# Tables of use sums kept for each half of the uses, in an eight-core PEER block

**Profile.** How to read it: one execution, slowest core, us unless ns; L and a number is a source line. 1 busy time by engine, 2 the same in 40 slices (tenths; PEclk the granted TensorE clock), 3 DMA queues, 4 the chain that set the end, 5 groups by cost and what they waited for, 6 DMA issues and landing times.

```text
span 779.2 us, 7861 instructions; the slowest of 8 cores (774.6 to 779.2 us)
## 1 busy us (share of the span) xinstructions
PE 613.7 (79%) x2908; PEld 318.2 (41%) x2908; DVE 308.4 (40%) x810; ACT 185.8 (24%) x492; POOL 194.9 (25%) x137
## 2 busy tenths in 40 slices
PE   3999969898899999979779555463554897899865
PEld 1544523333456653434225444352441342464311
DVE  3011010111002120111749998669999438243111
ACT  0110100111222011002105999940870000000001
POOL 3000000000000000000315478549584533324400
PEclk9999987999999999999965755555565999999998
DMA  8999999999999999999999999999999999999991
GB/s 267 337 343 345 332 339 338 334 346 340 346 338 338 341 339 340 345 337 339 345 336 339 340 335 336 341 343 329 344 330 346 329 342 336 337 327 338 340 336 63
DMA packets 37065, 257.11 MB, mean 330 GB/s; under 512 B 5372, under 2 KB 5500, under 8 KB 6012
## 3 DMA queue, kind: packets, MB, share of 16 engines
q1 hardware_dynamic: 18514, 132.29, 50.0%
q0 software_dynamic: 18432, 124.05, 46.8%
q10 hardware_dynamic: 80, 0.26, 0.2%
HBM read 266.24 MB, written 0.52 MB: 342 GB/s over the span
## 4 chain that ended last, share of the span: by engine, by line
DMA 41%; PE 34%; ACT 11%; DVE 10%; issue 2%; SPq 1%; POOL 0%; POOLq 0%; ACTq 0%
DMA w_raw<-weights 24%; DMA raw_slots<-peer_v,v_idx 16%; PE ps_g L942 11%; PE ps_g L928 7%; ACT dist L483 5%; DVE raw_slots L846 4%; PE ps_g L1183 4%; ACT ob L490 3%; PE ps_t L952 3%; DVE z_slot L846 2%; PE ps_x L1002 2%; PE ps_s L982 2%; ACT oa L486 2%; DVE ps_x L714 1%; SPq L270 1%
## 5 line engine op out<-in xcount | busy, mean ns | idle before, releaser
L942 PE MATMUL ps_g<-w_raw,op 128*64 128x512 f32 x512 | 127.8, 627 | 20.9 <-DMA w_raw<-weights 19.7
L321 POOL DMA_INDIRECT z_slot<-peer_u,idx x18 | 34.1, 1896 | 396.8 <-DVE idx L698 365.1
L846 DVE SCALAR_TENSOR_TENSOR raw_slots<-raw_slots,n 128x2048 f32<-128x2048 f32 x41 | 92.5, 2287 | 8.3 <-DMA raw_slots<-peer_u,idx 8.2
L1183 PE MATMUL ps_g<-raw_slots,foldc 128*64 128x512 f32 x320 | 75.9, 610 | 19.9 <-DMA raw_slots<-peer_v,v_idx 18.4
L321 POOL DMA_INDIRECT raw_slots<-peer_u,idx x41 | 77.7, 1896 | 20.2 <-issue 11.5
L942 PEld LDWEIGHTS ps_g<-w_raw,op 128*64 128x64 f32 x512 | 34.4, 141 | 82.8 <-issue 54.0
L928 PE MATMUL ps_g<-w_raw,xg 128*128 128x512 f32 x128 | 58.1, 614 | 12.0 <-DMA w_raw<-weights 12.0
L326 POOL DMA_INDIRECT raw_slots<-peer_v,v_idx x40 | 42.9, 1073 | 72.8 <-PE ps_g L1183 50.5
L952 PEld LDWEIGHTS ps_t<-cst,ysb 128*128 128x128 f32 x304 | 38.4, 198 | 33.2 <-issue 30.8
L1183 PEld LDWEIGHTS ps_g<-raw_slots,foldc 128*64 128x64 f32 x320 | 21.0, 138 | 67.2 <-issue 33.5
L942 PE MATMUL ps_g<-w_raw,hgd 128*64 128x512 f32 x128 | 36.8, 701 | 14.3 <-DMA w_raw<-weights 14.1
(11 more groups left out here) (204 smaller groups left out, 767.8 us busy)
## 6 DMA issues: line engine op xcount, KB each, us to landing
w_raw<-weights SPq DMA_DIRECT2D x120, 1024.0 KB, 33.0
memf<-mem_f SPq DMA_DIRECT2D x1, 2048.0 KB, 36.8
x_fm<-x_win SPq DMA_DIRECT2D x1, 1024.0 KB, 7.3
poolw<-pool_w SPq DMA_DIRECT2D x1, 1024.0 KB, 27.4
keyf<-keys SPq DMA_DIRECT2D x1, 1024.0 KB, 28.1
raw_slots<-peer_u,idx POOLq DMA_INDIRECT x41
raw_slots<-peer_v,v_idx POOLq DMA_INDIRECT x40
z_slot<-peer_u,idx POOLq DMA_INDIRECT x18, 21.3
```

What stands on the lines that cost most here:

```text
L321: pool.indirect_dma_start(slot[n % SLOTS], None, peer_u, bass.IndirectOffsetOnAxis(ap=idx[:, i, k:k + 1], axis=0)).then_inc(rows_in[n % SL ...
L846: dve.scalar_tensor_tensor(rows, rows, 1.0, n3[:, :], ALU.mult, ALU.mult, accum_out=dots[:, i, k:k + 1]).then_inc(dot_ok, 1)
L942: ins = pe.matmul(bank[half, :], a, w, start=j == 0 and n < 2, stop=last and n >= 2)
L1183: ins = pe.matmul(ps_g[b][s * TOK:(s + 1) * TOK, :], foldc[:, i, k], slot[m % SLOTS][:, c * COLS:(c + 1) * COLS], start=False, stop=n == T ...
```

**Starting point.**

| | before |
|---|---|
| time, median of 3 runs | 780.28 us (778.95 to 780.66) |
| the profiled execution's own time | 781.03 us |
| its span, first to last instruction, slowest core | 779.2 us (cores 774.6 to 779.2) |
| TensorE matmul busy | 613.7 us (79%) |
| VectorE busy | 308.4 us (40%) |
| ScalarE busy | 185.8 us (24%) |
| GpSimd busy | 194.9 us (25%) |
| DMA | 257.11 MB, mean 330 GB/s |
| chain that ended last | DMA 41%, TensorE 34%, ScalarE 11%, VectorE 10% |

**Reference program.**

```python
def peer_experts(n, idx, gates, u_table, v_table):
    ...
    def block(args):
        xb, ib, gb = args
        ue = jnp.take(u_table, ib, axis=0)
        a = jax.nn.gelu(jnp.einsum('td,thkd->thk', xb, ue), approximate=False)
        a = a * gb.astype(xb.dtype)
        ve = jnp.take(v_table, ib, axis=0)
        return jnp.einsum('thk,thkd->td', a, ve)
```

**Modification.** The table of sums becomes two: `tab[:, 0]` for the uses of tiles 0 to 31, `tab_late` for tiles 32 to 63. VectorE (`use_tables`) joins them: where each half has exactly one use of an expert, the other half's sum is added to its own; elsewhere each half keeps its own sum. A mask of the joined entries (`cross`) stays in SBUF, and `late_table` uses it to add the early coefficients to the late table, so the second lookups of the last 32 tiles read one table instead of two. An expert with three or four uses can now have a pair found within a half.

```diff
--- before.py
+++ after.py
@@ -34,6 +34,7 @@
 LOWEST = -3.4e38
 
 
+
 ONE = 16384
 FOUR = 4
 SETS = TILES // FOUR
@@ -160,6 +161,8 @@
     r_row = at("r_row", [P, M], F32, r_r)
     tab = at("tab", [P, 2, P], F32, r_r)
     tab2 = at("tab2", [P, P], F32, region(4 * P))
+    tab_late = at("tab_late", [P, P], F32, region(4 * P))
+    cross = at("cross", [P, P], F32, region(4 * P))
     iota = at("iota", [P, P], F32, region(4 * P))
     pcol = at("pcol", [P, 2], F32, region(32))
 
@@ -241,6 +244,7 @@
             sem("dot_ok"), sem("gate_ok"), sem("gelu_ok"), sem("add_ok"), sem("fc_ok"))
         iota_ok, nab_ok, dist_ok, oa_ok1, ob_ok, at_ps, oat_ok, ob_used = (
             sem("iota_ok"), sem("nab_ok"), sem("dist_ok"), sem("oa_ok1"), sem("ob_ok"), sem("at_ps"), sem("oat_ok"), sem("ob_used"))
+        sums_ok, use_ok, late_ok = sem("sums_ok"), sem("use_ok"), sem("late_ok")
         tab_ok, lk_ps, lk_ok, vix_ok, gone_ok = sem("tab_ok"), sem("lk_ps"), sem("lk_ok"), sem("vix_ok"), sem("gone_ok")
         ob1_ok, cb_ok, cb_used, cd_ok, cd_used, c2_ps, c2_ok = (
             sem("ob1_ok"), sem("cb_ok"), sem("cb_used"), sem("cd_ok"), sem("cd_used"), sem("c2_ps"), sem("c2_ok"))
@@ -523,7 +527,8 @@
                     gelu_gate(0)
             turned(SETS - 1)
             act.wait_ge(ob_used, TILES)
-            act.activation(tab[:, 0], ps_s[:, 0:P], ACT.Copy).then_inc(tab_ok, 1)
+            act.activation(tab[:, 0], ps_s[:, 0:P], ACT.Copy).then_inc(sums_ok, 1)
+            act.activation(tab_late[:, :], ps_s[:, P:2 * P], ACT.Copy).then_inc(sums_ok, 1)
             gelu_gate(1)
             for s in range(SETS // 2):
                 gone_sums(s)
@@ -531,8 +536,6 @@
             act.activation(tab[:, 1], ps_t[0][:, 0:P], ACT.Copy).then_inc(tab_ok, 1)
             gelu_gate(2)
             gelu_gate(3)
-            act.wait_ge(cd_used, HALF)
-            act.activation(tab2[:, :], ps_t[1][:, 0:P], ACT.Copy).then_inc(tab_ok, 1)
 
             act.activation(fsum[:, 6:7], cst[:, C_ONE:C_ONE + 1], ACT.Sqrt)
             for b in range(2):
@@ -706,6 +709,26 @@
                 link(dve.tensor_scalar(pcol[:, 1:2], pcol[:, 0:1], float(ONE), None, ALU.add))
                 link(dve.tensor_scalar(own[:, :], iota[:, 0:TILES], float(P), pcol[:, 1:2], ALU.mult, ALU.add))
                 dve.tensor_scalar(below[:, :], own[:, :], -1.0, None, ALU.mult).then_inc(iota_ok, 1)
+
+            def use_tables():
+
+                dve.wait_ge(sums_ok, 2)
+                early, late = tab[:, 0], tab_late[:, :]
+                one_early, one_late = tab[:, 1], tab2[:, :]
+                dve.scalar_tensor_tensor(one_early, early, float(2 * ONE) - 0.5, early, ALU.is_lt, ALU.mult)
+                link(dve.scalar_tensor_tensor(one_late, late, float(2 * ONE) - 0.5, late, ALU.is_lt, ALU.mult))
+                link(dve.scalar_tensor_tensor(cross[:, :], one_early, 0.5, one_late, ALU.is_gt, ALU.mult))
+                dve.tensor_tensor(tab[:, 0], early, cross[:, :], ALU.add)
+                link(dve.scalar_tensor_tensor(one_early, one_late, 0.5, one_early, ALU.is_gt, ALU.mult))
+                link(dve.tensor_tensor(tab_late[:, :], late, one_early, ALU.add))
+                dve.sem_inc(use_ok, 1)
+
+            def late_table():
+
+                dve.wait_ge(tab_ok, 1)
+                dve.wait_ge(cd_used, HALF)
+                link(dve.scalar_tensor_tensor(cross[:, :], cross[:, :], 0.5, tab[:, 1], ALU.is_gt, ALU.mult))
+                dve.tensor_tensor(tab2[:, :], ps_t[1][:, 0:P], cross[:, :], ALU.add).then_inc(late_ok, 1)
 
             def lookup(n):
 
@@ -847,6 +870,8 @@
                                          accum_out=dots[:, i, k:k + 1]).then_inc(dot_ok, 1)
                 if i in (1, 2) and k == 12:
                     coefficients(i - 1)
+                if n == 32:
+                    use_tables()
                 if 32 <= n < 43:
                     for m in range(3 * (n - 32), min(HALF, 3 * (n - 32) + 3)):
                         lookup(m)
@@ -881,6 +906,7 @@
             seconds(7)
             for n in range(HALF + TOPK, TILES):
                 gone_sum(n)
+            late_table()
             for s in range(SETS // 2, SETS):
                 seconds(s)
 
@@ -1117,13 +1143,16 @@
                 ins.then_inc(at_ps, 1)
                 for n in uses:
                     pe.wait_ge(ob_ok, n + 1)
-                    pe.matmul(ps_s[:, 0:P], oa[:, n], ob[:, s % 2, n % FOUR], start=n == 0, stop=n == TILES - 1).then_inc(ob_used, 1)
+                    late = n // HALF * P
+                    pe.matmul(ps_s[:, late:late + P], oa[:, n], ob[:, s % 2, n % FOUR], start=n % HALF == 0,
+                              stop=n % HALF == HALF - 1).then_inc(ob_used, 1)
 
             def lookups(s):
                 if s >= 2:
                     pe.wait_ge(lk_ok, FOUR * (s - 1))
+                table = tab[:, 0] if s < SETS // 2 else tab_late[:, :]
                 for n in range(FOUR * s, FOUR * s + FOUR):
-                    ins = pe.matmul(ps_x[s % 2][:, n % FOUR * P:n % FOUR * P + P], oat[:, n], tab[:, 0], start=True, stop=True)
+                    ins = pe.matmul(ps_x[s % 2][:, n % FOUR * P:n % FOUR * P + P], oat[:, n], table, start=True, stop=True)
                 ins.then_inc(lk_ps, 1)
 
             def gone_table(i):
@@ -1139,26 +1168,23 @@
             def second_lookups(s):
                 if s >= 2:
                     pe.wait_ge(c2_ok, s - 1)
-
-                early = s < SETS // 2
                 if s == SETS // 2:
-                    pe.wait_ge(tab_ok, 3)
+                    pe.wait_ge(late_ok, 1)
+                table = tab[:, 1] if s < SETS // 2 else tab2[:, :]
                 for n in range(FOUR * s, FOUR * s + FOUR):
                     at_key = second_ps[s % 2][:, n % FOUR * P:n % FOUR * P + P]
-                    ins = pe.matmul(at_key, oat[:, n], tab[:, 1], start=True, stop=early)
-                    if not early:
-                        ins = pe.matmul(at_key, oat[:, n], tab2[:, :], start=False, stop=True)
+                    ins = pe.matmul(at_key, oat[:, n], table, start=True, stop=True)
                 ins.then_inc(c2_ps, 1)
 
             pe.wait_ge(oat_ok, SETS)
-            pe.wait_ge(tab_ok, 1)
+            pe.wait_ge(use_ok, 1)
             for s in range(SETS // 2):
                 lookups(s)
             gone_table(0)
             gone_table(1)
             for s in range(SETS // 2, SETS // 2 + 2):
                 lookups(s)
-            pe.wait_ge(tab_ok, 2)
+            pe.wait_ge(tab_ok, 1)
             for s in range(2):
                 second_lookups(s)
             for n in range(TILES):
```

**After the run.** Faster: a run takes 0.55% less time than it did.

The changed kernel took 776.34 us (median of 5, 774.78 to 778.98) against 780.22 us before (median of 5): ratio 0.9945, 95% interval 0.9928 to 0.9961, that is 4.3 us faster (3.0 to 5.6).

A forecast was written before the change was run, and what follows sets the result against it. The prediction took DMA to bound the kernel where the change acts: 780.3 us, less 4.3 for bytes not gathered, plus 0.3 for added steps, gives 776.3 us, range 773.8 to 779.0.

The forecast's parts named there:

- fewer rows of `peer_v` fetched, at the rate of a full DMA: In the gathers of `peer_v`: 1.45 MB less to move at 337 GB/s takes 4.3 us off the end.
- The count of rows: In the gathers of `peer_v`: sums for each half drop 1,419 rows instead of 1,242, 177 more.
- The price of a byte: In the `peer_v` gathers: bytes taken out save time at the full DMA's 337 GB/s, 4.3 us for 1.45 MB.
- The added VectorE steps: Before the first lookups: six VectorE steps and one ScalarE copy, some 2.5 us, mostly covered by queued gathers; 0.3 us charged.
- The way to the other side: VectorE's later lookups delay the first `peer_v` gathers; DMA queue runs dry by over 4.3 us, time near 782; slower 0.04.
- TensorE's shed work: In the second lookups: 64 records of 0.275 us go, about 14 to 17 us, worth nothing directly as DMA is full.

**Why the prediction was right.**

**The cause is the bytes.** The step "fewer rows of `peer_v` fetched, at the rate of a full DMA" carried the whole forecast gain, and it is the one that the runs bear out. With the pairs dropped as before and every other part of the change left in place, the kernel took 1.0007 times the time before (0.9982 to 1.0031); with the new drops it took 0.9945 (0.9928 to 0.9961), on another chip. Between the two the instructions are the same; what differs is that 1.54 MB, 188 rows per core, aren't fetched. On the chip of that run itself, the new drops with TensorE's removed lookups put back took 0.9942 (0.9923 to 0.9962), so the gain of 4.3 us comes from the bytes.

**The count of rows.** It was worked out as 177 more dropped rows from one number of the page, the 124.05 MB of the software queue, which gave 1,241 dropped rows, almost exactly an even draw's 1,242. The traces show 188 on average over the cores (151 to 215), from 1,237 to 1,426 dropped rows. The estimate was 6% low, worth 0.3 us.

**The price of a byte.** It was taken as one over the rate of the full DMA, 337 GB/s, or 3.0 us per MB, giving 4.3 us. Fetching all 11.68 MB of dropped rows again cost 31.3 us in one execution, 2.7 us per MB, so 1.54 MB are worth 4.1 us; at 3.0 us per MB they would be 4.6 us. If 2.7 holds, the two small errors, in rows and in price, go opposite ways. The measured gain, 4.3 us within 3.0 to 5.6, can't tell the two prices apart, and that the median of 776.34 us falls on the predicted 776.3 us to a tenth is luck. The Trainium skill, "HBM Reference", Specifications, gives about 358 GB/s as the effective rate of each core when the two cores of a memory domain both stream. This case's traces agree with a ceiling of that kind, slightly lower: 319 to 346 GB/s in every 20 us stretch of the slowest core from 440 to 760 us, at DMA shares of 0.92 and more, in the kernel before, the changed one, the one with the old drops and the one that fetches every row.

**The added VectorE steps.** The prediction allowed 0.3 us for some 2.5 us of new work, because gathers already queued would keep DMA busy. The six steps took 1.7 us, and DMA stayed at shares of 0.94 or more on all cores between 520 and 550 us (two cores with the longest pauses in issuing moved 321 GB/s there instead of 334 to 340, in the one execution profiled). All of the change apart from the drops came to 0.5 us, within -1.4 to +2.4 us, so 0.3 us is neither refuted nor confirmed. The Trainium skill, "VectorE: DVE Perf Modes", the section on the trn2 errata, gives (N + 151)/0.96 ns for a float32 tensor-tensor add, measured there at N = 512 and 2048. Taken on to N = 128 that is an estimate of 291 ns; the trace agrees, with 291 ns for such an add, and 292 to 293 ns for the other steps shown.

**The way to the other side is real, but begins behind the change's own delay.** It was that VectorE's later lookups could run the DMA queue dry. With 24 more steps, 7.8 us, the queue did run dry, for 5.0 us per core on average, and the kernel took 0.9996 times the time before (0.9982 to 1.0009): all of the gain gone. Beyond the change's own 1.7 us, between 1.4 and 4 us of delay are covered, by the bytes that were missed and by the times.

**TensorE's shed work.** The prediction put 14 to 17 us fewer of TensorE's time at no gain. The size was too large, by about two: it came from 64 matmul records of 275 ns, but these overlap. Before the change two of them started every 0.22 us (start, length, engine, line):

```profile
685.21 0.39 PE L1150 MATMUL ps_x<-tab,oat 128*128 128x128 f32 x2
685.43 0.39 PE L1148 MATMUL ps_x<-tab,oat 128*128 128x128 f32 x2
```

So 64 take about 7 us, and with the old drops, where they are missing as well, TensorE's busy time fell from 608.8 to 603.8 us on average over the cores. The worth was right. With those 64 records made again the ratio was 0.9942 (0.9923 to 0.9962), the same as without them. Even a TensorE that is 96% busy for 20 us (19.18 us between 720 and 740 us) cost nothing, since row data still came at 329 GB/s and TensorE waited for it afterwards.

What stays open: whether the new VectorE steps cost anything at all below about 2 us, how long a delay the queued gathers cover, and whether a dropped row costs 2 ns or nothing of the 24 ns that its fetch would take.

**What to carry to other kernels.**

Where DMA is full from end to end, count bytes first: bytes saved, divided by the rate of the full stretches, predicted this gain of half a per cent well inside its interval, and the TensorE work that went away counted for nothing. Delays upstream of a full queue are free only up to its depth: look at how long the issuing engine already pauses there, and at GB/s beside the busy share, since here 7.8 us more of delay cost about 4 us. Don't add up the lengths of matmul records: look at how far apart they start. To prove such a cause, neutralise it with a constant and keep every instruction; here the bound of the one-use masks was raised so that every half counted as having one use.

**What the hardware showed unexpectedly.**

A row whose index is out of bounds isn't free of traffic: the packets of a core stayed at 37064 or 37065 (18432 of them in the software queue) with 1,447 rows dropped and with none, and those under 512 B were 5576 instead of 4129, one more for each dropped row. The gain per dropped row came to 22 ns in one execution, against 24 ns for 8 KB at 337 GB/s, a difference that a single execution can't settle. The slack of a queue also differs between cores of one execution: under the same delay of 7.8 us DMA was idle for 2.1 us on one core and for 7.3 us on another.
